# Group norm of a recurrence spread over its rounds, its low parts split between GpSimd and VectorE

## The edit

Group norm is taken apart by quads and put into the stage list. The mean is one product with a block matrix of 1/64, without gathering and spreading. The norm of quad m - 2 and the bonus of quad m - 1 are steps of round m; the third and the fourth quad's norm, the gates, the gating (`gated`, in three groups of tiles), the high and low parts and the first eight output units follow the last solve. The products r*k of the bonus move from GpSimd to VectorE; the low parts of the first four tiles are made by GpSimd, the others by VectorE. Gates take one bank set for both units. The old group_tensor keeps the second eight output units; group_scalar and group_vector go. Four buffers exchange addresses, and on ScalarE one step of the factors moves ahead of the copies of r and of v. The core of the diff:

```diff
-        rk = [sb("rk0", [P, T], at=where["acc"]), sb("rk1", [P, T], at=where["reset"])]
+        rk = [sb(f"rk_{home}", [P, T], at=where[home]) for home in ("acc", "reset", "wa_hi", "diag")]
...
             factors(0)
             factors(1)
+            factors(2)
             r_out(0)
-            factors(2)
...
             v_out(0)
             factors(6)
+            factors(7)
             v_out(1)
-            factors(7)
...
-        FILL = {(1, 0): ("gain", -1), (1, 1): ("gift", -1), (1, 2): ("query", -1), (1, 3): ("own", -1),
-                (2, 0): ("mak_mrk", 0, 0), (2, 1): ("link", -1, 1), (2, 2): ("mak_mrk", 0, 1), (2, 3): ("link", -1, 2),
-                (3, 0): ("mrb", 0), (3, 1): ("link", -1, 3), (3, 2): ("a_tok", 0), (3, 3): ("link", -1, 4),
-                (4, 0): ("b_tok", 0), (4, 1): ("link", -1, 5), (4, 2): ("k_tok", 0), (4, 3): ("link", -1, 6),
-                (5, 0): ("mak_v", 0, 0), (5, 1): ("mak_v", 0, 1), (5, 2): ("y", -1, 0), (5, 3): ("y", -1, 1)}
+        FILL = {(1, 0): [("gain", -1)], (1, 1): [("gift", -1)], (1, 2): [("query", -1)], (1, 3): [("own", -1)],
+                (2, 0): [("mak_mrk", 0, 0)], (2, 1): [("link", -1, 1), ("g_vt", -1)], (2, 2): [("g_mean", -2)], (2, 3): [("link", -1, 2), ("mak_mrk", 0, 1)],
+                (3, 0): [("mrb", 0)], (3, 1): [("link", -1, 3)], (3, 2): [("a_tok", 0), ("g_bonus", -1)], (3, 3): [("link", -1, 4)],
+                (4, 0): [("b_tok", 0), ("g_var", -2)], (4, 1): [("link", -1, 5)], (4, 2): [("k_tok", 0), ("g_rec", -2)], (4, 3): [("link", -1, 6), ("g_rstd", -2)],
+                (5, 0): [("mak_v", 0, 1)], (5, 1): [("mak_v", 0, 0)], (5, 2): [("y", -1, 0)], (5, 3): [("y", -1, 1)]}
 
         BONUS_AT = [(2, 1), (2, 3), (3, 1), (3, 3), (4, 1), (4, 3), (5, 2), (5, 3)]
...
-                    name, back, *more = FILL[l, n]
-                    if m == 0 and (l, n) in BONUS_AT:
-                        return [("bonus", BONUS_AT.index((l, n)))]
-                    return [(name, m + back, *more)] * exists(back)
+                    bonus = [("bonus", k) for k, at in enumerate(BONUS_AT) if m == 0 and at == (l, n)]
+                    return bonus + [(name, m + back, *more) for name, back, *more in FILL[l, n] if exists(back)]
...
                 if m == QUADS:
-                    yield from [("gain", m - 1), ("gift", m - 1), ("link", m - 1, 1), ("query", m - 1), ("link", m - 1, 2), ("own", m - 1)]
-                    yield from [("link", m - 1, c) for c in range(3, CHUNKS - 1)] + [("y", m - 1, u) for u in two]
+                    last, ahead = m - 1, m - 2
+                    yield from [("gain", last), ("gift", last), ("g_mean", ahead), ("link", last, 1), ("query", last), ("link", last, 2), ("own", last),
+                                ("link", last, 3), ("g_vt", last), ("link", last, 4), ("g_var", ahead), ("link", last, 5), ("gates", 0), ("link", last, 6),
+                                ("g_rec", ahead), ("gated", 0), ("y", last, 0), ("y", last, 1), ("low", 0), ("g_rstd", ahead), ("g_bonus", last),
+                                ("gates", 1), ("gated", 1), ("g_mean", last), ("low", 1), ("out", 0), ("out", 1), ("out", 2), ("g_var", last),
+                                ("g_rec", last), ("out", 3), ("out", 4), ("g_rstd", last), ("gated", 2), ("low", 2), ("out", 5), ("out", 6), ("out", 7)]
                     return
...
+        GATED = (range(0, 4), range(4, 6), range(6, 8))
+        RK_AT = (0, 1, 2, 3, 0, 1, 0, 1)
+        RK_AFTER = {("z", 0, l, 1): range(2 * l - 2, min(2 * l, KT)) for l in LEVELS}
+        def group_banks(m, x_bank, one):
+            return x_bank if m == QUADS - 2 else one
+
+        def bonus_home(m, u):
+            return (rk[u][:], k_arr[:, u, :], k_arr[:, 2 + u, :], r_arr[:, u, :])[m]
...
-                    pe.wait_ge(*cg("rk", m))
-                    pe.matmul(z_bank[0][0:HEADS, :], r_gather[:, m, :], rk[m % 2][:], start=m == 0, stop=m == KT - 1).then_inc(*cp.tell(*st))
+                    pe.wait_ge(*cv("rk", m))
+                    pe.matmul(z_bank[0][0:HEADS, :], r_gather[:, m, :], rk[RK_AT[m]][:], start=m == 0, stop=m == KT - 1).then_inc(*cp.tell(*st))
...
-                    pe.wait_ge(*cv("mak_v", m, 1, 1))
+                    pe.wait_ge(*cv("mak_v", m, 0, 1))
...
-                        pe.wait_ge(*(ca("own", m - 1, 1) if u else cv("query", m - 1, 1)))
+                        pe.wait_ge(*(ca("g_vt", m - 1, 1) if u else cv("query", m - 1, 1)))
...
                     done.then_inc(*cp.tell(*st))
                 elif name == "mrb":
-                    pe.wait_ge(*cv("mak_mrk", m, 0, 1))
+                    pe.wait_ge(*(cv("g_mean", m - 2, 1) if m >= 2 else cv("mak_mrk", m, 0, 1)))
                     gram(one, m, a_arr, r_arr, 0).then_inc(*cp.tell(*st))
                 elif name == "a_tok":
                     pe.wait_ge(*cv("mak_mrk", m, 1, 1))
...
                                 done = pe.matmul(other[u][half(1 - p), q * P:(q + 1) * P], s_arr[:, 2 * m + u, chunk(2 * q + p)], ident[:], start=True, stop=True)
                     done.then_inc(*cp.tell(*st))
                 elif name == "b_tok":
-                    pe.wait_ge(*cv("mrb", m, 1))
+                    pe.wait_ge(*(cv("g_bonus", m - 1, 1) if m else cv("mrb", m, 1)))
                     transposed(one, m, a_arr).then_inc(*cp.tell(*st))
                 elif name == "k_tok":
-                    pe.wait_ge(*ca("a_tok", m, 1))
+                    pe.wait_ge(*(ca("g_var", m - 2, 0) if m >= 2 else ca("a_tok", m, 1)))
                     transposed(other, m, k_arr).then_inc(*cp.tell(*st))
                 elif name == "mak_v":
                     u = st[2]
                     pe.wait_ge(*ca("k_tok" if u else "b_tok", m, 1))
+                    if u == 0 and m >= 2:
+                        pe.wait_ge(*cv("g_rstd", m - 2, 1))
                     for j in two:
                         for q in four:
                             for p in two:
...
                         for j in two:
                             done = pe.matmul(z_bank[j][half(j), chunk(c)], state[half(j), u, c, :], r_arr[half(j), 2 * m + u, chunk(c)], start=True, stop=True)
                     done.then_inc(*cp.tell(*st))
+                elif name == "g_vt":
+                    banks = x_bank if m == QUADS - 1 else other
+                    pe.wait_ge(*(cv("g_mean", m - 1, 1) if m == QUADS - 1 else ca("own", m, 1)))
+                    for u in two:
+                        for t in range(TT):
+                            done = pe.transpose(banks[u][:, t * P:(t + 1) * P], v_arr[:, t, (2 * m + u) * P:(2 * m + u + 1) * P], ident[:])
+                    done.then_inc(*cp.tell(*st))
+                elif name == "g_bonus":
+                    banks = x_bank if m == QUADS - 1 else one
+                    pe.wait_ge(*(cv("g_rstd", m - 1, 1) if m == QUADS - 1 else cv("mrb", m + 1, 1)))
+                    for u in two:
+                        done = pe.matmul(banks[u][:], spread[0:HEADS, 2 * m + u, :], head_a[0:HEADS, :], start=True, stop=True)
+                    done.then_inc(*cp.tell(*st))
+                elif name == "g_mean":
+                    banks = group_banks(m, x_bank, one)
+                    pe.wait_ge(*cv("y", m, 1, 1))
+                    if m < QUADS - 2:
+                        pe.wait_ge(*cv("mak_mrk", m + 2, 0, 1))
+                    elif m == QUADS - 2:
+                        pe.wait_ge(*ca("x", QUADS - 1, 5, 1, 1))
+                    else:
+                        pe.wait_ge(*cv("gated", 1, 1))
+                    for u in two:
+                        done = pe.matmul(banks[u][:], block[:], a_arr[:, 2 * m + u, :], start=True, stop=True)
+                    done.then_inc(*cp.tell(*st))
+                elif name == "g_var":
+                    sums = other[0] if m < QUADS - 2 else group_banks(m, x_bank, one)[0]
+                    pe.wait_ge(*ca("g_mean", m, 1))
+                    if m < QUADS - 2:
+                        pe.wait_ge(*ca("a_tok", m + 2, 1))
+                    elif m == QUADS - 2:
+                        pe.wait_ge(*ca("g_vt", QUADS - 1, 1))
+                    for u in two:
+                        done = pe.matmul(sums[0:HEADS, :], gather[:, 2 * m + u, 0:HEADS], r_arr[:, 2 * m + u, :], start=u == 0, stop=u == 1)
+                    done.then_inc(*cp.tell(*st))
+                elif name == "g_rstd":
+                    banks = group_banks(m, x_bank, one)
+                    pe.wait_ge(*cv("g_rec", m, 0))
+                    if m < QUADS - 2:
+                        pe.wait_ge(*ca("b_tok", m + 2, 1))
+                    for u in two:
+                        done = pe.matmul(banks[u][:], spread[0:HEADS, 2 * m + u, :], s_arr[0:HEADS, 2 * m + 1, :], start=True, stop=True)
+                    done.then_inc(*cp.tell(*st))
+                elif name == "gates":
+                    if m == 0:
+                        pe.wait_ge(*cv("query", QUADS - 1, 1))
```

(142 more changed lines are left out.)

29 lines of the change are left out of this document (1 added, 28 removed).

## The computation

```python
    S, y = lax.scan(step, S0, xs)          # 16 heads of 64, S is 64 x 64
    mean = jnp.mean(y, axis=-1, keepdims=True)
    var = jnp.mean(jnp.square(y - mean), axis=-1, keepdims=True)
    y = ((y - mean) * lax.rsqrt(var + GN_EPS)).reshape(B, T, C)
    y = y * gn_g + gn_b
    bonus = jnp.sum(r_h * k_h * r_k, axis=-1, keepdims=True) * v_h
    y = y + bonus.reshape(B, T, C)
    return (y * g) @ w_o                   # g = sigmoid(xg @ g1) @ g2
```

## The kernel as it stood

| what | value |
|---|---|
| median of three runs | 2950.77 us |
| profiled execution | 2963.54 us, span 2961.7 us |
| TensorE busy | 2751.0 us (93%) |
| VectorE / ScalarE busy | 1064.4 us (36%) / 610.4 us (21%) |
| GpSimd busy | 1774.1 us (60%) |
| stretch 940 to 980 us: TensorE busy, granted clock | 35.85 of 40 us, 0.59 |
| stretch 820 to 900 us: TensorE busy, granted clock | 63.88 of 80 us, 1.00 |

### Its profile

How to read it: one execution, slowest core, us unless ns; L and a number is a source line. 1 busy time by engine, 2 the same in 40 slices (tenths; PEclk the granted TensorE clock), 3 DMA queues, 4 the chain that set the end, 5 groups by cost and what they waited for, 6 DMA issues and landing times.

```text
span 2961.7 us, 49011 instructions
## 1 busy us (share of the span) xinstructions
PE 2751.0 (93%) x18522; PEld 2215.5 (75%) x18522; DVE 1064.4 (36%) x1616; ACT 610.4 (21%) x1157; POOL 1774.1 (60%) x1831
## 2 busy tenths in 40 slices
PE   8999978977787989999899999889999989999998
PEld 6888867666773678888788887668888878777677
DVE  2222053772443343330533311575333124022255
ACT  2111024422342121110211100252111001244121
POOL 5777667663330357776577776566677655645555
PEclk9999979988997789999899999899999998999899
DMA  4333312210000123333233333323333322322212
GB/s 129 94 93 96 93 39 86 75 51 3 4 4 1 47 68 96 96 96 96 65 93 96 96 96 89 107 86 111 89 96 96 96 82 72 91 61 67 80 36 82
DMA packets 116795, 226.00 MB, mean 76 GB/s; under 512 B 13088, under 2 KB 13856, under 8 KB 115616
## 3 DMA queue, kind: packets, MB, share of 16 engines
q1 hardware_dynamic: 114624, 209.46, 24.9%
q10 hardware_dynamic: 2016, 14.22, 1.3%
HBM read 221.53 MB, written 2.10 MB: 76 GB/s over the span
## 4 chain that ended last, share of the span: by engine, by line
PE 85%; DVE 6%; issue 3%; POOL 3%; ACT 3%; DMA 0%; DVEq 0%; SPq 0%; POOLq 0%; ACTq 0%
PE bank L221 22%; PE bank L223 22%; PE bank L222 22%; PE bank L299 2%; PE bank L1127 1%; POOL turn_a L1804 1%; PE bank L332 1%; DVE acc L295 1%; PE bank L1145 1%; PE bank L1081 1%; PE bank L1142 1%; PE bank L2228 1%; PE bank L2056 1%; POOL w_raw L1265 1%; PE bank L2047 1%
## 5 line engine op out<-in xcount | busy, mean ns | idle before, releaser
L207 POOL TENSOR_TENSOR w_lo<-w_raw,w_hi 128x512 fp32r<-128x512 f32 x778 | 1046.4, 1345 | 915.0 <-PE bank L223 843.1
L221 PE MATMUL bank<-x_hi,w_hi 128*128 128x512 f32 x2064 | 824.3, 399 | 28.9 <-POOL w_lo L207 13.0
L223 PE MATMUL bank<-x_hi,w_lo 128*128 128x512 f32 x2064 | 818.1, 396 | 0.0
L222 PE MATMUL bank<-x_lo,w_hi 128*128 128x512 f32 x2064 | 818.1, 396 | 0.0
L212 POOL TENSOR_SCALAR w_hi<-w_raw 128x512 fp32r<-128x512 f32 x778 | 555.1, 713 | 4.7 <-DMA w_raw<-weights 4.7
L221 PEld LDWEIGHTS bank<-x_hi,w_hi 128*128 128x128 f32 x2064 | 394.1, 191 | 120.5 <-issue 10.8
L223 PEld LDWEIGHTS bank<-x_hi,w_lo 128*128 128x128 f32 x2064 | 393.1, 190 | 88.7
L222 PEld LDWEIGHTS bank<-x_lo,w_hi 128*128 128x128 f32 x2064 | 393.7, 191 | 86.0
L520 DVE TENSOR_TENSOR f<-bank,rstd 128x512 f32<-128x512 f32 x88 | 56.7, 686 | 629.5 <-PE bank L223 622.8
L221 PE MATMUL bank<-mid_hi,w_hi 128*128 128x512 f32 x704 | 276.7, 393 | 0.7 <-POOL w_lo L207 0.7
L222 PE MATMUL bank<-mid_lo,w_hi 128*128 128x512 f32 x704 | 276.5, 393 | 0.0
(11 more groups left out here) (384 smaller groups left out, 3316.2 us busy)
## 6 DMA issues: line engine op xcount, KB each, us to landing
w_raw<-weights SPq DMA_DIRECT2D x778, 256.0 KB, 2.6
ada_w<-ada_in ACTq DMA_DIRECT2D x8, 1536.0 KB, 6.7
h<-xT SPq DMA_DIRECT2D x4, 512.0 KB, 7.1
out<-f SPq DMA_DIRECT2D x8, 256.0 KB, 2.2
mask_b<-mask_b_in ACTq DMA_DIRECT2D x1, 640.0 KB, 5.2
spread<-spread_in SPq DMA_DIRECT2D x1, 512.0 KB, 7.4
window<-window_in ACTq DMA_DIRECT2D x1, 512.0 KB, 4.0
masks<-masks_in SPq DMA_DIRECT2D x1, 320.0 KB, 7.3
```

Of the source, the lines that this page charges most:

```text
L207: pool.tensor_tensor(w_lo[:, (n - 1) % RW, :], w_raw[:, (n - 1) % RS, :], w_hi[:, (n - 1) % RW, :].bitcast(F32), ALU.subtract).then_inc(w_ ...
L221: pe.matmul(o, w_hi[:, s, c], hi, start=first, stop=False)
L222: pe.matmul(o, w_hi[:, s, c], lo, start=False, stop=False)
L223: done = pe.matmul(o, w_lo[:, s, c], hi, start=False, stop=last)
```

## Measured

Run time went down by 1.6%.

The changed kernel takes 2901.61 us (median of four runs, 2897.73 to 2910.47) against 2951.55 us before (median now of four); the ratio, which is not the quotient of these medians, is 0.9835 with a 95% interval of 0.9808 to 0.9861. Its profiled execution took 2910.47 us with a span of 2908.6 us.

A forecast was written before the change was run, and what follows sets the result against it. The prediction took group norm running alone after the recurrence, with TensorE waiting between its stages, as the cost to remove; 2950.8 - 56 (last stretch) + 17 (rounds) - 3 (r*k off GpSimd) = 2909 us, range 2888 to 2930.

The forecast's parts named there:

- the last stage: From the last solve to the squares after the first output half: spreading the norm saves about 56 us of some 129.
- y ended: After the last solve: links and y end near 928 us instead of 916.8, products, reciprocal and gating coming first on VectorE.
- The mean of the last pair: After the last y: gates, the bonus and the third pair's end bring this mean to about 938 us.
- the stage ended: At the end of the first output half: six output units cover most of the last pair's norm, ending near 967 us.
- TensorE waits for VectorE and ScalarE between the steps of the old norm: From the last y sum to the first output product: norm runs alone, TensorE waiting for VectorE or ScalarE between stages.
- the first round: In the recurrence: products r*k of 1.26 us leave GpSimd's chain before e_mat, giving about 3 us back.
- The rounds that took the norm in: In the recurrence: added norm and bonus work gives TensorE about 20 us more, of which 17 us are charged.

## Review

### Why the prediction was right in its total, and where steps of it failed

The forecast of 2909 us, 2888 to 2930, held the measured 2901.61 us. Its terms did not all hold; that the total came within 7.4 us is partly luck, for one term was set 20 us too low and two others 12 us too well.

The main cause of the gain is the last stage, as forecast: from the last solve to the squares of the first output half it went from 132.89 to 84.25 us. With only the products r*k moved and the norm left after the recurrence, that stage still took 135.47 us. The forecast was 56 us less, it was 48.6. Counted from the start of the last solve, y ended after 38 us, as forecast. The mean of the last pair began after 52.1 us instead of 48, and the stage ended after 84.3 instead of 77: scale and bonus took 3.77 and 3.78 us, about twice the 1.95 us of a pair at the upper clock level, the second gate unit ran at the lower level for most of its products, and the last low part was waited for 2.10 us.

The forecast gave as the reason for this gain that TensorE waits for VectorE and ScalarE between the steps of the old norm. That step failed: from 916.9 to 1000 us TensorE was idle for only 8.0 of 83.1 us. Its idle time in the whole stage hardly changed: 132.89 - 115.01 = 17.9 us before, 84.25 - 67.07 = 17.2 after. The stage did not shrink by waiting less. It shrank because TensorE's busy time fell by 47.9 us, and the norm's products account for all of that: they took 67.6 us of the stage before and 18.4 after. Products moved into the rounds, eight of forty fp32 products were dropped, and the norm's products ran faster. Their 67.6 us ran at a granted clock that averaged 0.64 between 917 and 1000 us; all of them in the changed kernel, those in the rounds included, took 39.8 us. At 0.94 us a product (the changed kernel's eight variance products took 7.5 us) and 1.02 us for eight transposes, forty products and 32 transposes would take 41.7 us, an estimate from these rows; so by this estimate the lower level alone had cost some 26 us.

The term that failed by most was the first round. The forecast took back 3 us there, the sum of a few operations of 1.26 us that stood on the chain. It was 23.1 us (77.96 to 54.84). Most of that was not GpSimd's work but its wait, and the clock behind it. GpSimd makes the products r*k and the masked matrices in one order. With two buffers each product from the third on waited 3.3 to 5.4 us for the bonus product reading its buffer, and the next level's matrix waited behind it. TensorE waited 17.0 us for the matrices, 7.4 of them for the first, which no product r*k holds up, and its granted clock in that round was 0.72. Put back into the changed kernel, GpSimd with two buffers gave a first round of 73.29 us and 2924.15 us in all; GpSimd with four buffers and no such wait gave 54.85 us and 2903.66 us. So the wait and the clock were worth 18.4 us. The Trainium skill, "PSUM — Partial Sum Buffer", section "Engine vs sequencer instructions", states that the queues of ScalarE, VectorE and GpSimd are strict FIFO; the trace agrees, the matrices of levels three to five each began after the waiting products ahead of them. The round with 11.5 us of waiting for the matrices had a clock of 0.72 and 11.3 us more busy time for the same 1281 records than the one with 3.5 us of waiting and 0.88. The Trainium skill, "TensorE: Matmul & The Clock Gate", section "What's actually happening", states that the throttled clock is the default and that activity releases it; the two runs agree, the one with the longer waits at 0.72 and the other at 0.88.

The forecast had no term for ScalarE's step of the factors that moved ahead of the copies of v. With r*k on GpSimd in two buffers as before, the rest of the change shortened the first round by 4.7 us (77.96 to 73.29); with r*k on VectorE in both kernels, by 2.9 us (57.74 to 54.84). In both comparisons the wait for the first matrix fell from 7.44 to 2.91 us. That the moved step did it is read from the order of the work in the traces; no run moved it alone.

The rounds that took the norm in grew as forecast: 17 us were charged, 21.6 us measured in this trace. Four traces with the same rounds took 137.33, 129.52, 134.15 and 132.00 us for the third and fourth, against 116.37 and 118.47 without norm in them, so 15.8 us on the mean, and the granted clock orders them (0.95 and 0.95, 1.00 and 1.00, 0.95 and 1.00, 0.95 and 1.00). The growth is TensorE's busy time, 18.6 us more on the mean; its idle time in the two rounds was 19.9 to 22.0 us with the norm in them and 22.8 and 24.6 without. A reciprocal of 0.54 instead of 3.34 us did not shorten the two rounds clear of that scatter (136.55 us); mean and scale products cut to 64 columns gave 128.75 us, too near the lowest trace to tell. So the traces point to the added products and the clock; which product's work sets the growth stays open.

GpSimd's low parts carry nothing. VectorE in its place gave 2901.28 us and a last stage of 84.18 us against 84.25.

So 56 - 17 + 3 = 42 us were forecast; in the profiles it was 48.6 - 21.6 + 23.1, 50.1 us. The miss of 20 us in the first round was more than half made up by two terms that were set 7.4 and 4.6 us too well.

### What to carry to other kernels

Ask of every operation of a helper engine what it waits for and what stands behind it in that engine's order, not only how long it runs: a 1.26 us product with a reused buffer held back the matrix of the next level, and two more buffers, with the last two products moved behind the last matrix, gave the same 18 us as moving the work to VectorE. Before you call a stretch one of waiting, compare its idle time with its busy time: here 8.0 of 83.1 us were idle, and the rest was products at a low clock. The time of such a chain in the profile is not its price elsewhere: taken apart and put among other products, what was left of it took 39.8 us instead of 58.1 (67.6 less the 9.5 of the eight dropped products). And when an engine is swapped for another, look first whether anybody waited for it; here four low parts ended 15.9 us ahead of the first output product when GpSimd made them, and 13.3 us ahead when VectorE did.

### What the runs showed of the hardware that was not expected

A stretch where TensorE was recorded busy 75.06 of 83.10 us, the old group norm, still had a granted clock of 0.64. A reciprocal on 16 rows of 512 took 3.34 us on VectorE, about five times the 0.69 us of a sum on 128 rows of 512, and on 64 columns 0.54 us. Four low parts took 4.95 us on GpSimd and 2.50 on VectorE, a ratio of 1.98. The Trainium skill, "GPSIMD Engine Reference", section "3.1 Elementwise — side-by-side cycle accounting", gives a ratio of 1.96 for an fp32 tensor_tensor add of 2048 columns, and the traces agree.
